# Attention probabilities scaled on GpSimd by two scalars a row instead of a product made on VectorE

### What is the reference?

```python
gates = jax.nn.sigmoid(gl).reshape(B, S, G, R, 3)
p_s = masked_softmax(ss, m_s)
o_s = jnp.einsum('bqgrm,bqgmd->bqgrd', p_s, v_sel)
p_w = masked_softmax(sw, m_w)
o_w = jnp.einsum('bqgrk,bkgd->bqgrd', p_w, vwb)
o = gb[..., 0:1] * o_c + gb[..., 1:2] * o_s + gb[..., 2:3] * o_w
```

### What was edited?

GpSimd waits for the reciprocal instead of the product, and multiplies each head and branch of an item in an instruction of its own, `tensor_scalar` with two scalars a row: the reciprocal and the gate. VectorE's product, its wait and the tile `scl` are gone. Before its first item GpSimd waits until the gates are there.

```diff
         def scale_item(pool, it):
 
-            pool.wait_ge(scale_d, it + 1)
-            nb = 4 if ITEMS[it][0] == 0 else 2
-            v = lambda ap: ap.rearrange("p (a b) -> p a b", a=nb)
-            pb_ = probs[:, prob_slot(it)]
-            nc.gpsimd.tensor_tensor(v(pb_), v(pb_), bc(scl[:, it, 0:nb], 512 // nb, 2),
-                                    ALU.mult).then_inc(scaled, 1)
+            if it == 0:
+                wait_taken(pool, ("glT",))
+            pool.wait_ge(recip_d, it + 1)
+            i, _, g, rp_, br = ITEMS[it]
+            nb = 4 if i == 0 else 2
+            w = 512 // nb
+            for c in range(nb):
+                head = g * R + 2 * rp_ + (c // 2 if i == 0 else c)
+                at = 3 * head + 1 + (c % 2 if i == 0 else br)
+                pb_ = probs[:, prob_slot(it), c * w:(c + 1) * w]
+                m = nc.gpsimd.tensor_scalar(pb_, pb_, rrec[:, it, c:c + 1], gate[:, i, at:at + 1], ALU.mult, ALU.mult)
+            m.then_inc(scaled, 1)
...
             def item_scale(it):
 
-                i, gp, g, rp_, br = ITEMS[it]
-                nb = 4 if i == 0 else 2
+                nb = 4 if ITEMS[it][0] == 0 else 2
                 wait_taken(dve, ("s", it))
                 V.reciprocal(rrec[:, it, 0:nb], rsum[:, it, 0:nb]).then_inc(recip_d, 1)
-                dve.wait_ge(recip_d, it + 1)
-                h0 = g * R + 2 * rp_
-                gv = gate[:, i].rearrange("p (h b) -> p h b", b=3)[:, h0:h0 + 2]
-                if i == 0:
-                    V.tensor_tensor(scl[:, it].rearrange("p (r b) -> p r b", r=2), rrec[:, it].rearrange("p (r b) -> p r b", r=2),
-                                    gv[:, :, 1:3], ALU.mult).then_inc(scale_d, 1)
-                else:
-                    V.tensor_tensor(scl[:, it, 0:2], rrec[:, it, 0:2], gv[:, :, 1 + br], ALU.mult).then_inc(scale_d, 1)
```

More of the change, by code:

```diff
@@ L266, in program @@
         rrec = sb("rrec", [P, NI, 4])
-        scl = sb("scl", [P, NI, 4])
         gate = sb("gate", [P, TT, 48])
@@ L391, in program @@
         recip_d = sem("recip_d")
-        scale_d = sem("scale_d")
         scaled = sem("scaled")
```

### What does the profiler show before the change?

How to read it: one execution, slowest core, us unless ns; L and a number is a source line. 1 busy time by engine, 2 the same in 40 slices (tenths; PEclk the granted TensorE clock), 3 DMA queues, 4 the chain that set the end, 5 groups by cost and what they waited for, 6 DMA issues and landing times.

```text
span 314.8 us, 5857 instructions
## 1 busy us (share of the span) xinstructions
PE 307.0 (98%) x2228; PEld 261.5 (83%) x2228; DVE 239.4 (76%) x423; ACT 184.5 (59%) x391; POOL 46.3 (15%) x51
## 2 busy tenths in 40 slices
PE   8999999999999999999999999999999899999993
PEld 6799788878799897787688889999997678798882
DVE  2978993989889969998848825387598997488941
ACT  3883561477693776857446834757374106998432
POOL 1003001131311352456000100000000100132000
PEclk9999999999999999999999999999999999999997
DMA  7999999064802900070170984364573425001011
GB/s 219 397 369 359 294 367 368 7 262 104 165 2 70 200 1 2 0 269 0 67 271 0 346 309 130 144 220 149 174 260 114 155 79 193 1 3 67 2 67 67
DMA packets 27820, 49.34 MB, mean 157 GB/s; under 512 B 2377, under 2 KB 6737, under 8 KB 27793
## 3 DMA queue, kind: packets, MB, share of 16 engines
q1 hardware_dynamic: 24896, 44.32, 42.9%
q10 hardware_dynamic: 2384, 2.63, 2.6%
q0 software_dynamic: 512, 2.03, 1.7%
HBM read 47.92 MB, written 1.05 MB: 156 GB/s over the span
## 4 chain that ended last, share of the span: by engine, by line
PE 90%; DVE 7%; issue 2%; ACT 0%; DVEq 0%
PE bank L587 83%; PE bank L766 4%; DVE qk L1173 1%; DVE w_lo L1114 1%; PE bank L631 1%; PE bank L689 1%; DVE y_hg L1442 1%; PE bank L841 1%; DVE y_hg L1436 0%; DVE q L1289 0%; DVE prod L1184 0%; DVE qk L1186 0%; DVE y_hg L1430 0%; PE bank L744 0%; PE bank L739 0%
## 5 line engine op out<-in xcount | busy, mean ns | idle before, releaser
L1114 DVE TENSOR_TENSOR w_lo<-raw,w_hi 128x1024 fp32r<-128x1024 f32 (+1 forms) x80 | 87.3, 1143 | 21.8 <-ACT w_hi L871 21.6
L871 ACT ACTIVATE w_hi<-raw 128x1024 fp32r<-128x1024 f32 (+1 forms) x80 | 72.6, 966 | 15.7 <-PE bank L587 11.6
L587 PE MATMUL bank<-w_hi,h_hi 128*128 128x512 f32 x192 | 78.1, 407 | 0.8 <-DVE w_lo L1114 0.8
L587 PE MATMUL bank<-w_hi,h_lo 128*128 128x512 f32 x192 | 75.1, 391 | 0.0
L587 PE MATMUL bank<-w_lo,h_hi 128*128 128x512 f32 x192 | 75.1, 391 | 0.0
L587 PE MATMUL bank<-h_hi,w_hi 128*128 128x256 f32 x224 | 64.3, 287 | 0.0
L587 PE MATMUL bank<-h_lo,w_hi 128*128 128x256 f32 x224 | 63.4, 283 | 0.0
L587 PE MATMUL bank<-h_hi,w_lo 128*128 128x256 f32 x224 | 63.4, 283 | 0.0
L587 PEld LDWEIGHTS bank<-h_hi,w_hi 128*128 128x128 f32 x224 | 42.9, 192 | 1.1 <-issue 0.8
L587 PEld LDWEIGHTS bank<-w_hi,h_hi 128*128 128x128 f32 x192 | 36.1, 188 | 9.0 <-issue 2.1
L587 PEld LDWEIGHTS bank<-h_lo,w_hi 128*128 128x128 f32 x224 | 42.9, 192 | 0.3
(11 more groups left out here) (207 smaller groups left out, 401.2 us busy)
## 6 DMA issues: line engine op xcount, KB each, us to landing
raw<-in_hg SPq DMA_DIRECT2D x16, 1024.0 KB, 7.0
raw<-in_nsa SPq DMA_DIRECT2D x10, 1024.0 KB, 8.2
raw<-in_nsa_out SPq DMA_DIRECT2D x8, 512.0 KB, 8.2
raw<-in_hg_out SPq DMA_DIRECT2D x4, 1024.0 KB, 6.2
raw<-in_nsa SPq DMA_DIRECT2D x2, 1120.0 KB, 7.2
raw<-in_nsa SPq DMA_DIRECT2D x8, 256.0 KB, 6.0
w<-in_w1k SPq DMA_DIRECT2D x2, 1024.0 KB, 12.8
w<-in_w1v ACTq DMA_DIRECT2D x2, 1024.0 KB, 7.1
```

What stands on the lines that cost most here:

```text
L587: return nc.tensor.matmul(o, lhsT, rhs, start=start, stop=stop, skip_group_check=True)
L871: m = nc.scalar.activation(dst, src, ACT.Copy)
L1114: m = V.tensor_tensor(lo, src, hi.bitcast(F32), ALU.subtract)
```

### How fast was the old version?

| what | value |
|---|---|
| time, median of 3 runs | 316.68 us (316.5 to 317.04) |
| the profiled execution: its own time, its span | 316.97 us, 314.8 us |
| TensorE busy over the span | 307.0 us (98%) |
| VectorE, ScalarE, GpSimd busy | 239.4, 184.5, 46.3 us |
| TensorE's waits from 78 to 156 us, all together | 0.2 us (for VectorE's L1275) |
| TensorE busy from 86 to 156 us | 70.0 of 70.0 us |
| granted TensorE clock | 0.995 of full speed |

### What was expected?

The prediction took TensorE to set the pace where the change acts, counted nothing for VectorE's removed work and added 0.2 us for the first item: 316.68 + 0.2 = 316.9 us, range 316.2 to 317.9.

### What happened to the run time?

New time over old: 1.0092, so slower.

The changed kernel takes 319.75 us (median of 5 runs, 318.27 to 320.94) against 316.87 us (316.5 to 317.16). The ratio is 1.0092, 95% interval 1.0067 to 1.0116: slower by about 2.9 us.

The account below looks back on a forecast made before the run.

Parts of the forecast that it names:

- VectorE's relief: VectorE's 24 removed products and waits, about 6 us of its time, lie beside TensorE's path; counted as no gain.
- The price of a GpSimd item: Four 128x128 pieces for each of the first eight items take 1.45 us instead of 1.04; later items about 1.1.
- the one with the least slack: First item, at most 0.25 us before its transposes; at 1.45 us it costs TensorE 0.15 to 0.3 us.
- The next tightest item: Item ending at 134.21 us, transposes at 135.67: 1.46 us of slack, enough even for a slower GpSimd.
- The strongest way to the other side: GpSimd pieces take 0.6 us, first item 2.7, TensorE stands 1.4, total 318.1 us; slower by over 0.2% had chance 0.2.

### Why was the prediction wrong?

The prediction was 316.9 us, no change; the kernel became slower, 319.75 us against 316.87 (ratio 1.0092, 1.0067 to 1.0116), outside the range of 316.2 to 317.9.

**The main cause.** GpSimd's scaling of the third item (item 2) was cut from one instruction into four, and a burst of VectorE went in between: six splits of weights without a gap, each reading two tiles in SBUF, which begin 0.4 us after the item does. While the burst runs, GpSimd's second and third piece take 2.01 and 1.92 us instead of 0.45; the item takes 4.77 us instead of the 1.04 us of one instruction, and TensorE stands 1.8 us before its transposes. With the burst held back until the item was scaled, and nothing else changed, the item took 1.75 us and the kernel 317.36 us: 2.4 us of the 2.9 come back (3.1 against the changed kernel timed beside it, 320.46 us).

**No gain from VectorE's relief: right.** The prediction counted nothing for VectorE's removed products, because TensorE went from group to group without waiting. VectorE's busy time fell from 239.4 to 233.7 us. With one GpSimd instruction an item and no product (the gates left out) the kernel took 316.67 us, ratio 0.9991 (0.9980 to 1.0002): no gain that can be told from none.

**The price of a GpSimd item: too small for the first eight.** The prediction took 1.45 us for four pieces from a select instruction that took 287 ns on 128x128; they took 1.74 to 1.76 us, since a 128x128 piece with two scalars takes 0.45 us. For the later items the estimate of 1.1 us was right. So the first item, rightly named as the one with the least slack (0.25 us between its end and its transposes), cost TensorE 0.5 us and not 0.15 to 0.3. That this is the smaller part is shown by the kernel with the burst held back: this was the only wait of TensorE for GpSimd left there, and the kernel took 0.49 us more than the one before.

**The step that failed: "The next tightest item ends at 134.21 before transposes at 135.67, 1.46 us, enough even for a slower GpSimd."** With it the prediction cleared all items behind the first. Slack is the time between the end of an item on GpSimd and its transposes on TensorE, and the step set it against durations that an instruction has by itself. The third item had 1.9 us of slack in the profile before, from its end at 94.74 us to its transposes:

```profile
96.63 0.44 PE bank L766 x4
```

That is more than the item named, and it lost it all, because its pieces were open to VectorE's burst: it took 4.77 us, and TensorE stood 1.8 us. The profile before held a sign. The item that the step names, at 132.25 us, took 1.96 us where the others took 1.04, and a split of VectorE had begun 0.16 us ahead of it:

```profile
132.09 1.22 DVE L1114 TENSOR_TENSOR w_lo<-raw,w_hi 128x1024 fp32r<-128x1024 f32 x1
```

A duration that nearly doubled for one of 24 equal instructions was used as a time and not asked for its cause.

**The strongest way to the other side had the right place for the smaller part and missed the larger.** It held that two scalars a row could cost GpSimd 0.6 us a piece, with a stall of 1.4 us at the first item and 318.1 us in all. A free piece took 0.45 us, that stall was 0.5 us, and the large stall stood at the third item. That its time lies nearer to the measured one is luck.

**Why the time varies more than before.** The nine timings of the changed kernel lie between 318.27 and 321.36 us, those of the kernel before between 316.33 and 317.43 us. In two traces of the changed kernel the same wait of 1.8 us stands in the same place. In one the granted clock stayed at 1.00; in the other it fell right behind the wait to 0.50, which is 1.2 instead of 2.4 GHz, and the same 70 matmuls took 9.95 instead of 8.58 us. With the four transposes between the wait and these matmuls that is 1.55 us in that execution. The kernels without this wait, the one with the burst held back and the one with one instruction an item, kept 1.00 in that stretch, and so did the changed kernel with VectorE's product put back, behind a wait of 1.7 us. Two other timings of the changed kernel (320.94 and 321.36 us) have the same lower mean clock, 0.993; that it fell at the same place in them is inferred and not shown by a trace. What decides in which execution it falls stays open.

**The sum.** In the first trace of the changed kernel the attention items, from the rotation's last sum to the last item's transposes, took 2.55 us longer than before. Of these, 2.3 us are the two waits for GpSimd; the four transposes behind each wait took 0.63 us where they had taken 0.53 and 0.44 us, some 0.3 us in all. In the second trace it is 4.11 us: the same 2.3 and 0.3 us, and 1.55 us by the clock. The first trace is of the shortest execution, 318.27 us; no trace shows the one at the median, 319.75 us.

### What carries over to other kernels?

Cutting one instruction into several is not only a question of their own times: each boundary is a place where another engine's burst can go in between, and an item that was safe because it had started first is not safe any more. So put each GpSimd item beside VectorE's bursts of instructions with two SBUF inputs on the timeline, and set its slack against the length of the burst: here 1.9 us against 3.8 us. And when one of many equal instructions takes twice as long in the profile, find out why before using its row in a sum.

### What did the runs show of the hardware?

- GpSimd's multiplication by two scalars a row takes 452 ns for 128x128 and 558 ns for 128x256 (fp32, medians of 18 and of 5 instructions in the changed kernel). From these two, by estimate, 106 ns are for 128 more elements a row, about 0.8 ns each, and some 0.35 us come with every instruction. So one 128x512 instruction with two inputs (1.04 us) is shorter than four pieces with one (1.74 us). The Trainium skill, "GPSIMD Engine Reference", section "4.1 Engine selection", calls one-input work on this engine roughly line-rate; and its section "1. Specifications" gives the engine 1.2 GHz, so 0.83 ns an element by estimate. For what an element adds the trace agrees (0.8 ns). What comes with every instruction made four pieces longer than one here.
- Beside a single split of VectorE, GpSimd lost less than that split's time: in the kernel before, one of 1.22 us had begun at 132.09 us, and GpSimd's instruction, begun at 132.25, took 1.96 us instead of 1.04. In the burst of six splits its held-back piece did not get its turn after the one split under way: begun at 93.49 us in the changed kernel, it ended at 95.50, when three of the six were done, and the next one at about 97.4, when all six were.
- A wait of TensorE of 1.8 us was followed by the lower granted clock (0.50) in one trace and not in another (1.00), from the same program.
